# Layer 0's end: the next norm's products one step later, and layer 1's first projections between the last two norms

**Trace summary.** One profiled execution on the slowest core, in us unless ns is written; L12 is line 12 of the kernel. 1 busy time (PEld: TensorE's weight loads), 2 busy tenths in 40 slices (PEclk: granted clock), 3 DMA queues, 4 the chain that ended last, 5 costly groups with the idle time before them and its releaser, 6 DMA issues.

```text
span 2796.5 us, 42321 instructions; the slowest of 8 cores (2781.6 to 2796.5 us)
## 1 busy us (share of the span) xinstructions
PE 2345.5 (84%) x14602; PEld 1208.5 (43%) x14602; DVE 1620.1 (58%) x2818; ACT 1261.9 (45%) x2306; POOL 641.4 (23%) x640
## 2 busy tenths in 40 slices
PE   3687878877678999999995977687776799999998
PEld 3334655444124455554442446554431244444444
DVE  1444876666634566666664448766574346666665
ACT  3655764665783511111135547646657733111112
POOL 1023442666400000000000323426582000000000
PEclk7899989988899999999997999898898999999999
DMA  9541940003305434541411203200032051221203
GB/s 189 181 65 16 92 40 1 9 1 46 46 1 151 76 61 76 76 61 31 62 61 70 42 1 24 16 1 9 1 46 46 29 137 31 31 45 31 46 16 121
DMA packets 167099, 145.76 MB, mean 52 GB/s; under 512 B 59052, under 2 KB 145196, under 8 KB 166640
## 3 DMA queue, kind: packets, MB, share of 16 engines
q0 software_dynamic: 140976, 83.56, 23.2%
q1 hardware_dynamic: 25920, 59.49, 6.2%
HBM read 200.37 MB, written 26.21 MB: 81 GB/s over the span
## 4 chain that ended last, share of the span: by engine, by line
PE 61%; ACT 11%; DVE 11%; issue 8%; POOL 5%; DMA 2%; DVEq 0%; POOLq 0%; ACTq 0%; SPq 0%
PE ps L1020 16%; PE ps L1007 16%; PE ps L989 6%; PE ps L736 5%; PE ps L485 3%; ACT X_PTa L1844 2%; PE ps L958 2%; POOL X_at L1951 2%; DMA Y_wm<-w_mod 2%; DVE W_ntmp L1136 1%; ACT H_hT L1591 1%; DVE Ym_mPT L1292 1%; PE ps L420 1%; DVE X_mh L1306 1%; PE ps L630 1%
## 5 line engine op out<-in xcount | busy, mean ns | idle before, releaser
L1020 PE MATMUL ps<-Y_hid,Y_yT 128*128 128x512 bf16 (+1 forms) x2304 | 491.3, 369 | 23.1 <-DVE X_xT L1528 23.1
L1871 ACT ACTIVATE Y_rl<-ps 128x512 f32<-128x512 f32 (+1 forms) x288 | 164.3, 573 | 713.4 <-PE ps L1007 701.1
L1007 PE MATMUL ps<-H_hT,Y_yT 128*128 128x512 bf16 (+1 forms) x2304 | 481.7, 367 | 2.3 <-DVE X_xT L1487 2.3
L1528 DVE SCALAR_TENSOR_TENSOR X_xT<-ps,C_modp,X_xT 128x512 f32<-128x512 f32 (+1 forms) x576 | 405.0, 720 | 65.3 <-PE ps L1020 28.7
L1510 DVE TENSOR_TENSOR Y_hid<-Y_rl 128x512 bf16<-128x512 f32 (+1 forms) x288 | 189.8, 663 | 316.2 <-ACT Y_rl L1871 315.6
L1020 PEld LDWEIGHTS ps<-Y_hid,Y_yT 128*128 128x128 bf16 x2304 | 223.9, 98 | 266.2 <-issue 31.2
L1007 PEld LDWEIGHTS ps<-H_hT,Y_yT 128*128 128x128 bf16 x2304 | 225.4, 98 | 247.0 <-issue 3.2
L989 PE MATMUL ps<-Y_yT,W_wo 128*128 128x512 bf16 (+1 forms) x864 | 182.3, 374 | 9.7 <-DVEq L396 9.7
L1844 ACT ACTIVATE X_PTa<-ps 128x1024 bf16<-128x1024 f32 x160 | 156.6, 1018 | 44.9 <-PE ps L949 25.7
L485 PE MATMUL ps<-H_hT,W_mw 128*128 128x512 bf16 (+1 forms) x640 | 137.0, 377 | 37.4 <-DVE W_graw L1175 30.7
L2106 POOL DMA_DIRECT2D Y_yT<-w_up x16 | 14.2, 889 | 634.8 <-PE ps L989 329.0
(11 more groups left out here) (278 smaller groups left out, 4243.5 us busy)
## 6 DMA issues: line engine op xcount, KB each, us to landing
xs_scratch<-X_xT SPq DMA_DIRECT2D x8, 2048.0 KB, 7.5
X_xT<-xs_scratch SPq DMA_DIRECT2D x8, 2048.0 KB, 20.2
Y_yT<-w_up POOLq DMA_DIRECT2D x16, 1024.0 KB, 8.4
Y_yT<-w_down POOLq DMA_DIRECT2D x32, 512.0 KB, 7.0
W_wm<-w_mod POOLq DMA_DIRECT2D x12, 1024.0 KB, 8.5
Y_xin<-x SPq DMA_DIRECT2D x16, 512.0 KB, 9.5
W_mw<-w_in POOLq DMA_DIRECT2D x8, 1024.0 KB, 15.7
out<-W_xo SPq DMA_DIRECT2D x16, 512.0 KB, 2.7
```

The costliest lines, as they stand in the source:

```text
L1007: mm = pe.matmul(ps[fc][:, 0:n], lhsT=wu[sl % 2][:, k, fc * 128:(fc + 1) * 128], rhs=hT[:, k, s0:s0 + n], start=k == 0, stop=k == 7)
L1020: mm = pe.matmul(ps[4 + i % 3][:, 0:n], lhsT=wd[sl % 2][:, 4 * (c // 4) + fc, (c % 4) * 128:(c % 4 + 1) * 128], rhs=hid[s % 2][:, fc, 0:n] ...
L1528: dve.scalar_tensor_tensor(out=xT[:, c, s0:s0 + n], in0=ps[4 + i % 3][:, 0:n], scalar=modp[l][:, 40 + c, j:j + 1], in1=xT[:, c, s0:s0 + n] ...
L1871: act.activation(out=rl[fc % 2][:, 0:n], in_=ps[fc][:, 0:n], func=AF.Relu)._wait_ge(*at("f_up", l, s, fc)).then_inc(*sig("f_rl", l, s, fc))
```

**Old kernel.**

| what | value |
|---|---|
| time, median of 3 runs | 2805.82 us (2792.78, 2805.82, 2934.91) |
| the profiled execution's own time | 2798.01 us |
| its span, slowest core (core 4) | 2796.5 us |
| mean granted TensorE clock of that core | 0.939 |
| PE busy | 2345.5 us, 84% of the span |
| DVE busy | 1620.1 us, 58% |
| ACT busy | 1261.9 us, 45% |
| chain that ended last | PE 61%, ACT 11%, DVE 11%, issue 8% |
| layer 0's last MLP steps and first units of layer 1 | about 1435 to 1585 us of the span |

**Reference program.**

```python
def rms_norm(x, g):
    xf = x.astype(jnp.float32)
    y = xf * lax.rsqrt(jnp.mean(xf * xf, axis=-1, keepdims=True) + EPS)
    return (y * g.astype(jnp.float32)).astype(x.dtype)

def modulate(h, shift, scale):
    return h * (1 + scale) + shift

def sq_relu_mlp(h, w_up, w_down):
    return jnp.square(jax.nn.relu(h @ w_up)) @ w_down
...
# per layer: u = modulate(rms_norm(x, norm1_g), ...) @ w_in     (q, k, v, o, gates, ...)
#            x += gate * (mixers(u) @ w_out)
#            x += gate * sq_relu_mlp(modulate(rms_norm(x, norm2_g), ...), w_up, w_down)
```

**Patch.** Three things, all between layer 0's last MLP steps and layer 1's third group of units. VectorE's norm products of a finished tile no longer follow the eight accumulations of a step as a block; they alternate with the eight accumulations of the following step (`dve_n_t(..., done - 1, c)`). ScalarE's shift of that tile moves to the following step too, ahead of that step's factor and square. After the last step, each engine does units of tile 0, norm of tile 3, units of tile 1, norm of tile 4; before, VectorE did the units of tile 0 and the norm of tile 4, ScalarE the norm of tile 4 and then the units, and TensorE all units after the last sum.

```diff
@@ pe_tail
             pe_n_sum(pe, l + 1, 1, nt - 1, ps[7])
+            for ti in range(2):
+                pe_m_units(pe, l + 1, ti)
@@ tensor
-            for ti in range(3 if l == 0 else 0, 5):
+            for ti in range(3 if l == 0 else 2, 5):
                 pe_m_units(pe, l, ti)
@@ dve_tail
                 if done >= 0 and l + 1 == DEPTH and c % 2 == 0:
                     dve_y_cp(dve, 8 * done + c)
-            if done >= 0 and l + 1 < DEPTH:
-                dve_n_tile(dve, l + 1, 1, done)
+                if done >= 1 and l + 1 < DEPTH:
+                    dve_n_t(dve, l + 1, 1, done - 1, c)
         if l + 1 < DEPTH:
-            dve_m_units(dve, l + 1, 0)
-            dve_n_tile(dve, l + 1, 1, nt - 1)
+            for ti in range(2):
+                dve_m_units(dve, l + 1, ti)
+                dve_n_tile(dve, l + 1, 1, nt - 2 + ti)
@@ vector
-            for ti in range(3 if l == 0 else 1, 5):
+            for ti in range(3 if l == 0 else 2, 5):
                 dve_m_units(dve, l, ti)
@@ act_tail
             if l + 1 < DEPTH:
+                if done >= 1:
+                    act_n_h(act, l + 1, 1, done - 1)
                 if done >= 0:
                     act_n_rs(act, l + 1, 1, done, ps[7])
-                    act_n_h(act, l + 1, 1, done)
                 if done >= -1:
                     act_n_sq(act, l + 1, 1, done + 1)
...
         if l + 1 < DEPTH:
+            act_m_units(act, l + 1, 0)
+            act_n_h(act, l + 1, 1, nt - 2)
             act_n_rs(act, l + 1, 1, nt - 1, ps[7])
+            act_m_units(act, l + 1, 1)
             act_n_h(act, l + 1, 1, nt - 1)
```

**Predicted.** TensorE was taken as bound by the norm's chain through VectorE and ScalarE. Idle gain 7.6 us plus 6 us of clock, about 14 us, took the profiled 2798 us to 2784, named as 2786 us, range 2771 to 2804 us.

**Effect.** Change in run time: -0.39%.

The kernel with the change took 2794.64 us (median of 20 runs) against 2808.82 us before (median of 20 on the same chips); the ratio is 0.9961, 95% interval 0.9944 to 0.9979. That is 0.39% faster, about 11 us, with 6 to 16 us inside the interval. The two medians include executions in the slower state that some executions of any kernel show, while the ratio compares only the others.

A forecast was written before the change was run, and what follows sets the result against it.

The forecast's parts named there:

- the first wait vanishes and the second shrinks to 1.5 us: TensorE's waits for accumulations behind norm products and a square: 3.65 us to vanish, 5.83 us to shrink to about 1.5.
- about 6 us idle in the last step, 7 us for the last square: TensorE, last MLP step: 6 us idle; last square about 16 us earlier, still leaving 7 us idle.
- two new waits of 5 us in the projections: TensorE: two new 5 us waits, as VectorE holds products of tiles 3 and 4 and the gate bank isn't emptied.
- Idle in sum: TensorE's idle where the change acts: 32.1 us becomes 1.5 + 6 + 7 + 10 = 24.5 us, gain 7.6 us.
- another 6 us back of the products that ran at the low clock: TensorE's slowed products: 6 us regained, from 0.84 us lost on each group of four.
- The last step, from the stretch to the whole: Whole kernel: about 14 us gained, all on the path; profiled 2798 us gives 2784, named as 2786 for upward scatter.
- The rival, units at half the clock for 30 us more: Projections: new waits keep the clock low, some eighteen units cost twice as much, ending at 2816 us; no separate chance given.

The follow-up runs named there:

- the first half alone: Kernel after with only norm products and shifts one step later, units not between the norms as in the change; ratio 0.9949 to before, stretch 134.7 us.
- the second half alone: Kernel before with only units of tiles 0 and 1 ahead of tile 4's norm, products in their own step; ratio 1.0011, stretch 148.4 us.

**Why the prediction was right on the waits and wrong on the clock and the base.**

The main cause of the measured outcome: making layer 1's norm products one step later, between the accumulations, lets ScalarE's Relu and square start earlier (its first Relu behind the first sum at 7.2 us into the stretch, 13.5 before), and the last sum of squares ends 15.6 us sooner (65.4 against 81.0 us into the stretch); the second half of the change, projections of tiles 0 and 1 between the last two norms, gives part of that back. With the first half alone the stretch from the first sum to the gate products took 134.7 us, with the second half alone 148.4, with both 141.1, before 149.2. So 14.5 us were won and 6.4 us lost again, 8 us in all; the whole kernel became 0.39% faster.

- Step "the first wait vanishes and the second shrinks to 1.5 us": right. Measured were none and 1.58 us.
- Step "about 6 us idle in the last step, 7 us for the last square": 3.81 us in one wait and four short ones of 0.30 us, where VectorE's pair of accumulation and product sets the pace, and 8.46 us. Near enough; 1 us too much and 1.5 us too little.
- Step "two new waits of 5 us in the projections, because VectorE holds products that wait for ScalarE while the gate unit's bank isn't emptied": right, 4.56 and 5.19 us. That this is their cause was shown: with eight temporaries in place of two between VectorE's products and ScalarE's shifts both waits went and the stretch fell to 127.7 us, the kernel to 0.9915 of before.
- Idle in sum: forecast from 32.1 to 24.5 us, a gain of 7.6. All waits together went from 34.4 (core 4) to 25.6 us (core 5), a gain of 8.8. That the two are so near is in part luck: the forecast left out a wait of 1.83 us that stood before, and the four short ones after.
- Step "another 6 us back of the products that ran at the low clock": this step failed. The term came to 0.2 us. In the profile before, the slowed groups of core 4 lose 0.84 + 1.05 + 0.84 + 1.68 + 0.69 + 1.32 + 1.7 + 0.1 + 0.3 = 8.5 us against the same groups at granted clock 1.0; after, on core 5, the two sums lose 1.55 and 1.68, the units 0.5, 2.93 and 1.55, the gate products 0.1, together 8.3 us. The waits that stayed (3.81 and 8.46 us) and the two new ones (4.56 and 5.19 us) kept the granted clock at 0.76 to 0.91 up to 1560 us, so the loss moved out of the MLP's last steps into the projections. The new waits are part of it: with the first half of the change alone, which has one wait of 6.04 us in their place, the same sum is 6.7 us (core 5), so even there only about 2 us came back. With the waits filled with products that nobody reads, the clock stayed at 1.00 and the stretch took 132.9 us, 8.2 us less: the full size of that loss, on the path.
- Idle and clock together are 8.8 + 0.2 = 9.0 us, where the stretch fell by 7.9 (149.0 to 141.1 us on these two cores); about 1 us in the seams between groups isn't resolved.
- The last step, from the stretch to the whole, failed too: the argument gave 14 us, but I subtracted them from the profiled 2798 us and named 2786, while the runs before had a median of 2805.8 and later 2808.8. The number so implied 20 to 23 us, and about 11 were measured. From the median of 2805.8 the same argument gives 2792. An argued difference belongs on the median that the result is compared with.
- The rival, units at half the clock for 30 us more: its mechanism was there, its size wasn't. The low clock cost 5.1 us in the units (0.5, 2.93, 1.55 and 0.1), as each busy group brought the clock back.

On the clock: before and after, it fell around waits of several us and rose in a long group of products. Not every such wait lowered it: before, the four products behind the wait of 3.65 us took 1.02 us, while those behind 5.83 and 5.16 us took 1.86 us, so those stretches held the lower of its two levels, 1.2 of 2.4 GHz, part of the time. The Trainium skill says in "TensorE: Matmul & The Clock Gate", section "Part 1: The HAM clock gate", that the level follows how busy the array has recently been. The trace agrees: with the waits filled by work of no use, 19.2 to 19.6 of 20 us busy, the clock stayed at 1.00.

**What to carry to other kernels.**

Before you put work with its own hand-offs between two halves of another chain, ask of each in-order engine what stands behind its first held instruction: here one copy of 0.28 us stood behind six products, and cost TensorE 5 us twice. Eight buffers in place of two between these engines gave back 13.4 us where reordering had given 8. And count the clock's share of a removed wait only together with the new waits: here two new ones of about 5 us kept the loss at 8.3 us in place of 8.5, and when they were gone, about 4.5 us of it went with them (the two groups of 56 products that had taken 15.18 and 13.80 us ran at the full clock, at which 56 take 12.25 us), though a wait of 8.47 us still stood ahead.

**What the runs showed of the hardware that I had not expected.**

Keeping TensorE busy through its waits with 97 products that nobody reads made the stretch of the changed kernel shorter, 141.1 to 132.9 us, since the useful products behind them ran 56 in 12.25 us and not in 15.18. Over the whole kernel the gain is not resolved: the ratio to the kernel before is 0.9954 (0.9938 to 0.9971) with them and 0.9961 (0.9944 to 0.9979) without. They have to be fitted: 36 of them begun after 4.31 us of idleness took 10.23 us, where without a gap ahead 36 took 7.93 us; they ended 6.06 us after the square that they should have bridged, and that version gained only 2.5 us in the stretch.
